# Reordered transfers, transposes and normalisations around the convolution, the mix weights and the end of a two-role decoder kernel

## What was changed

It makes seven moves.

- Role B's fourth token tile is loaded after the third one has landed instead of after the first half weight; the fifth now waits for that half weight.
- In role B's first `glu` phase the reloads of `U4` are no longer issued between the channel tiles, and the row outputs of `u` (`rows_out`) run after the first channel tile of the following phase, on banks 6 and 7 in turn.
- Role B's load into the buffer of its last v weights (a gate weight) is issued after the loads of the first two mix weights.
- Role A: in the first q pass the statistics and scaling of tiles 2 to 4 stand behind the rotation of the first two projections.
- Role A: one more K slot is held after a group's sample projection, and V caches may be fetched once the first group's sample projection is done.
- Role A: the statistics of the third token group move from the first mix iteration to the second, with the normalisations around them.
- Both: for the last token tile the products with `gbc` are made ahead for three of four pieces; the scaling by `r7` is split over ScalarE (two pieces) and VectorE (two).

```diff
     if H:
-        wtok.update({3: t_[0]})
         xload(2)
+        wtok.update({3: xtok[2], 4: t_[0]})
...
-    def v_pass(g, first, slot, mid=nothing):
+    def v_pass(g, first, slot, mid=nothing, keep=False):
...
-        done(('p', O3 + 512 * g))
+        if not keep:
+            done(('p', O3 + 512 * g))
...
     def rows_out(n):
-        S.op('pe', lambda e: e.transpose(out=PS[6][0:NR, 0:128], in_=u2[n % 2][...], identity=identf))
+        rk = PS[6 + n % 2] if H else PS[6]
+        S.op('pe', lambda e: e.transpose(out=rk[0:NR, 0:128], in_=u2[n % 2][...], identity=identf))
...
                 for ti, n4 in seq:          # glu, phase 0 of role B
                     half(ph, ti, n4)
-                    give_back()
                     mm(ti, n4, 1, 6 + n4)
...
-            ks['hold'] = 2 if g else 0
+            ks['hold'] = 3 if g else 0
...
-            while ... and vs['load'] <= vs['mm'] + 5 and have[bat[vs['load']][0]]:
+            while ... and vs['load'] <= vs['mm'] + 5 and (have[bat[vs['load']][0]] or (have[0] and bat[vs['load']][1] is not None)):
...
-        def half(ph, ti, n4):               # role B
-            flush()
         def slot(ph, ti, n4):
+            if ti == 0 and (n4 == 0 or ph == 3):
+                flush()
+                flush()
...
-        glu(pre, mid, slot, half)
+        glu(pre, mid, slot, nothing)
...
         def slot_q0(j):
-            if j < 2:
+            if j == 1:
+                flush()
                 flush()
...
-            tail = v_pass(g, tail, nothing)
+            tail = v_pass(g, tail, nothing, keep=g == 2)
...
+        def ahead0(j):                      # role A
+            if j + 3 < 9:
+                norm_a(j + 3)
+            if j + 2 < 9:
+                norm_b(j + 2)
+        def slot0(j):
+            if j < 2:
+                ahead0(j)
         def pre0(j):
...
-            if j + 3 < 9:
-                norm_a(j + 3)
-            if j + 2 < 9:
-                norm_b(j + 2)
+            if j > 1:
+                ahead0(j)
...
-        tail = q_pass(0, nothing, nothing, pre0)
+        tail = q_pass(0, nothing, slot0, pre0)
...
         w2_load(0)
         w2_load(1)
+        done(('p', O3 + 1024))
         gate(1)
...
         if not H and it == 0:
-            stats_of(2)
-            ln_apply(1, range(3, 5))
+            ln_apply(1, range(3, 6))
         if not H and it == 1:
-            ln_apply(1, range(5, 8))
+            stats_of(2)
+            ln_apply(1, range(6, 8))
...
+    y7 = af(P, 2048, 'y7')
+    def col(ap, j):
+        return ap[:, 512 * j:512 * j + 512]
+    def gm(j):
+        S.op('dve', lambda e: e.tensor_tensor(out=col(y7, j), in0=col(xacc[7], j), in1=col(gbc, j), op=ALU.mult))
     def piece(j):
         late(7)(j)
         S.op('act', ... Square of piece j, accum_out=stt[:, 10 + j:11 + j])
+        if j == 0:
+            gm(0)
...
+    gm(1)
     S.op('dve', lambda e: e.tensor_reduce(out=stt[:, 7:8], in_=stt[:, 10:14], axis=AX.X, op=ALU.add))
     r7 = stat(stt[:, 7:8], 7)
-    for j in range(4):
-        x_ = xacc[7][:, 512 * j:512 * j + 512]
-        S.op('dve', lambda e: e.scalar_tensor_tensor(out=x_, in0=x_, scalar=r7, in1=gbc[:, 512 * j:512 * j + 512], op0=ALU.mult, op1=ALU.mult))
-        S.dma('sp' if j % 2 else 'act', io['y'][896:1024, 512 * j:512 * j + 512], x_)
+    gm(2)
+    for j in (0, 1):
+        S.op('act', lambda e: e.activation(out=col(y7, j), in_=col(y7, j), func=AF.Copy, scale=r7))
+        S.dma('act', col(io['y'][896:1024, :], j), col(y7, j))
+    S.op('dve', lambda e: e.scalar_tensor_tensor(out=col(y7, 3), in0=col(xacc[7], 3), scalar=r7, in1=col(gbc, 3), op0=ALU.mult, op1=ALU.mult))
+    S.dma('sp', col(io['y'][896:1024, :], 3), col(y7, 3))
+    S.op('dve', lambda e: e.tensor_scalar(out=col(y7, 2), in0=col(y7, 2), scalar1=r7, scalar2=None, op0=ALU.mult))
+    S.dma('sp', col(io['y'][896:1024, :], 2), col(y7, 2))
```

More of the change, by code:

```diff
@@ L781, in rows_out @@
         rb_ = rowb[n % 2][0:NR, :]
-        S.op('pe', lambda e: e.transpose(out=PS[6][0:NR, 0:128], in_=u2[n % 2][:, TGG[2][1] - NR:TGG[2][1]], identity=identf))
+        rk = PS[6 + n % 2] if H else PS[6]
+        S.op('pe', lambda e: e.transpose(out=rk[0:NR, 0:128], in_=u2[n % 2][:, TGG[2][1] - NR:TGG[2][1]], identity=identf))
         if not H:
@@ L787, in rows_out @@
             S.op('act', lambda e: e.copy(out=c_[:, :, 0:30], in_=PS[6][:, 128:368].rearrange("p (s r) -> p s r", r=30)))
-        S.op('act', lambda e: e.copy(out=rb_, in_=PS[6][0:NR, 0:128]))
+        S.op('act', lambda e: e.copy(out=rb_, in_=rk[0:NR, 0:128]))
         if H:
@@ L1019, in vfetch @@
         def vfetch():
-            while vs['load'] < len(bat) and vs['load'] <= vs['mm'] + 5 and have[bat[vs['load']][0]]:
+            while vs['load'] < len(bat) and vs['load'] <= vs['mm'] + 5 and (have[bat[vs['load']][0]] or (have[0] and bat[vs['load']][1] is not None)):
                 g, ss, ii = bat[vs['load']]
@@ L1432, in emit_role @@
         if not H and it == 0:
+            ln_apply(1, range(3, 6))
+        if not H and it == 1:
             stats_of(2)
-            ln_apply(1, range(3, 5))
-        if not H and it == 1:
-            ln_apply(1, range(5, 8))
+            ln_apply(1, range(6, 8))
         if not H and it == 2:
```

## The program it belongs to

```python
def decoder_layer(x, pos, u_past, attend, ...):
    h = rms_norm(x, g_mix)
    z = h @ w_in                       # columns: glu | q | k | v | gate_conv | gate_attn
    glu = z[..., :o1] + b_glu
    u = glu[..., :D_CONV] * sigmoid(glu[..., D_CONV:])
    q, k = rope(z[..., o1:o2]), rope(z[..., o2:o3]);  v = z[..., o3:o4]
    gate_conv, gate_attn = sigmoid(z[..., o4:o5]), sigmoid(z[..., o5:])
    # depthwise conv of 31 taps + layer_norm + silu + (w_pw, b_pw); the last 30 rows of u are an output
    conv_out, new_conv = conv_branch(u, u_past, w_dw, b_dw, ln_g, ln_b, w_pw, b_pw)
    o_att, new_k, new_v = attend(q, k, v)
    x = x + (gate_conv * conv_out + gate_attn * (o_att @ w_o_att)) @ w_out
    hf = rms_norm(x, g_ffn)
    return x + (silu(hf @ w_gate) * (hf @ w_up)) @ w_down, new_conv, new_k, new_v
# D_MODEL 2048, D_CONV 1024, FFN_HIDDEN 5632; the output is rms_norm(x, g_final)
```

## Where the time went without the edit

| What | Value |
|---|---|
| time, median of 3 runs | 1976.17 us (1973.55 to 2167.55) |
| the profiled execution's own time | 1975.49 us |
| span of its slowest core (core 1) | 1973.1 us |
| spans of role A (cores 0, 2, 4, 6) | 1955.7, 1956.0, 1954.7, 1956.4 us |
| spans of role B (cores 1, 3, 5, 7) | 1973.1, 1970.3, 1968.3, 1972.8 us |
| TensorE busy on core 1 | 1914.1 us (97%) |
| VectorE, ScalarE busy on core 1 | 643.8 us (33%), 400.1 us (20%) |
| share of TensorE in the chain that ended last | 93% |

### Profiler output for the unedited kernel

One profiled execution on the slowest core, in us unless ns is written; L12 is line 12 of the kernel. 1 busy time (PEld: TensorE's weight loads), 2 busy tenths in 40 slices (PEclk: granted clock), 3 DMA queues, 4 the chain that ended last, 5 costly groups with the idle time before them and its releaser, 6 DMA issues.

```text
span 1973.1 us, 26814 instructions; the slowest of 8 cores (1954.7 to 1973.1 us)
## 1 busy us (share of the span) xinstructions
PE 1914.1 (97%) x10223; PEld 951.2 (48%) x10223; DVE 643.8 (33%) x1032; ACT 400.1 (20%) x641; POOL 128.6 (7%) x135
## 2 busy tenths in 40 slices
PE   4889999999999999999999999999999999999997
PEld 3555545555665344444444444444444444444443
DVE  4334372333321222222243504234152341414026
ACT  4555244122233112211032000000000000000013
POOL 0100000000001010010000000000000000000000
PEclk8989999999999999999999999999999999999999
DMA  8986634433445897566868897775876578664503
GB/s 220 191 213 153 124 51 75 68 65 55 75 75 62 149 116 97 101 109 135 222 80 149 128 150 128 136 114 113 150 128 123 112 128 148 96 109 68 91 17 155
DMA packets 204873, 230.78 MB, mean 117 GB/s; under 512 B 5069, under 2 KB 184253, under 8 KB 199745
## 3 DMA queue, kind: packets, MB, share of 16 engines
q0 software_dynamic: 185904, 127.93, 48.9%
q1 hardware_dynamic: 17010, 56.67, 9.1%
q10 hardware_dynamic: 1824, 44.37, 7.6%
HBM read 339.37 MB, written 61.35 MB: 203 GB/s over the span
## 4 chain that ended last, share of the span: by engine, by line
PE 93%; DMA 4%; DVE 1%; ACT 1%; issue 1%; SPq 0%; POOL 0%; DVEq 0%; POOLq 0%; ACTq 0%
PE ps L202 93%; DMA bb<-w_pw 2%; DMA bW<-w_in 1%; DMA ubd<-bubb 1%; DVE bhb L202 1%; ACT bjunk L202 1%; DMA bxb<-xown 0%; DVE bxacc L202 0%; DVE bdgc L202 0%; ACT bstats L202 0%; SPq L223 0%; POOL bW L223 0%; DVE bu L202 0%; POOLq L236 0%; ACT L202 0%
## 5 line engine op out<-in xcount | busy, mean ns | idle before, releaser
L202 PE MATMUL ps<-bmixT,bHW 128*128 128x512 bf16 x2816 | 609.6, 379 | 0.0
L202 PEld LDWEIGHTS ps<-bmixT,bHW 128*128 128x128 bf16 x2816 | 275.5, 98 | 331.8
L202 PE MATMUL ps<-bhT,bW 128*128 128x512 bf16 (+2 forms) x1792 | 353.4, 358 | 5.3 <-DVE bubb L202 4.8
L202 PE MATMUL ps<-bW,bhT 128*128 128x512 bf16 x1568 | 355.0, 379 | 0.0
L202 PE MATMUL ps<-bHW,baq 128*128 128x512 bf16 x1408 | 305.5, 379 | 0.0
L202 PEld LDWEIGHTS ps<-bhT,bW 128*128 128x128 bf16 x1792 | 178.1, 100 | 171.9 <-issue 14.4
L202 PEld LDWEIGHTS ps<-bW,bhT 128*128 128x128 bf16 x1568 | 178.7, 117 | 138.7 <-issue 1.4
L202 DVE TENSOR_TENSOR bxacc<-ps,bxacc 128x512 f32<-128x512 f32 x320 | 220.3, 691 | 66.9 <-DVE bxacc L202 34.1
L202 DVE TENSOR_TENSOR baq<-ps,bsgb 128x512 bf16<-128x512 f32 x88 | 60.9, 692 | 542.4 <-PE ps L202 542.4
L202 PEld LDWEIGHTS ps<-bHW,baq 128*128 128x128 bf16 x1408 | 137.8, 98 | 166.1
L202 ACT ACTIVATE bsgb<-ps 128x512 f32<-128x512 f32 x88 | 52.7, 599 | 792.6 <-PE ps L202 760.8
(11 more groups left out here) (102 smaller groups left out, 974.9 us busy)
## 6 DMA issues: line engine op xcount, KB each, us to landing
bW<-w_in POOLq DMA_DIRECT2D x42, 1024.0 KB, 15.0
bHW<-w_gate POOLq DMA_DIRECT2D x22, 1024.0 KB, 10.9
bHW<-w_up POOLq DMA_DIRECT2D x22, 1024.0 KB, 17.1
bHW<-w_down POOLq DMA_DIRECT2D x22, 1024.0 KB, 15.0
bU<-ubd SPq DMA_DIRECT2D x32, 258.0 KB, 6.8
bxb<-xhalo SPq DMA_DIRECT2D x8, 1024.0 KB, 10.4
bxb<-xown SPq DMA_DIRECT2D x8, 1024.0 KB, 9.9
bxacc<-xown SPq DMA_DIRECT2D x8, 1024.0 KB, 18.0
```

What stands on the lines that cost most here:

```text
L202: self.q[eng].append(lambda e: getattr(e, meth)(*a, **kw).then_inc(s, 1))
```

## Timing with the edit

Change in run time: -0.36%.

The kernel became slightly faster. Its undisturbed runs took 1967.77 and 1968.42 us, against 1973.55 to 1976.17 us before: a ratio of 0.9964, with a 95% interval of 0.9948 to 0.9981. (Runs in which one die was disturbed are left out throughout: here two of four, which put the plain median at 1999.93 us, and further down one of two with the gate weights first again.) That is about 7 us of the 17.5 that were forecast, and outside the range.

A forecast was written before the change was run, and what follows sets the result against it. The slowest core sets the time, so only TensorE's gaps on role B cores were counted. The terms 4.8 + 5.5 + 4.6 + 1.5 + 1.3, about 17.5 us, led to 1958 us, range 1951 to 1966.

The forecast's parts named there:

- Term 1: Role B's first glu phase: without the early reload, the second channel tile's store goes straight out; about 4.8 us back.
- strongest way to a slower kernel: Half weight 7 us late, and reloads put back by the new order stall the convolution 15 us more; about 1981 us.
- Term 2: Row transposes of u come after an eviction pair, on alternating banks, ending their wait for banks; about 5.5 us back.
- Term 3: Before the mix: the wait for w_pw ends, as mix weights no longer queue behind 2 MB of gate weights; 4.6 us.
- the gate weights have slack: Role B's gate weights can be loaded after the mix weights, being needed only eight iterations later.
- Term 4: Start of role B: the fourth token tile loads once tile 2 has landed, sharing the engines with the half weight; 1.5 us.
- Term 5: At the end: four multiplies in a row become two each on two engines, g products made ahead; about 1.3 us.
- The 17 us in hand: Role A has 17 us in hand and loses waits of its own, so it should not become the end.

## Looking back

### Why the prediction was wrong

The forecast was 1958 us, 17.5 us below the kernel before (its five terms add to 17.7); the changed kernel took about 1968 us, 7 us below it. The direction and the role that sets the end were right, and the small terms for the start and the end came out near. The terms for the two middle stages failed.

**The main cause: two removed waits had another wait right behind them, which the change itself left in place or moved up.** On core 1 TensorE waited 15.2 us in total for the three items that the change was aimed at in the middle stages (the `u` buffer, the mix weight, the banks of the transposes); afterwards it waited 15.4 us for the convolution's reload, the attention output, a ScalarE result and what was left of the banks. The forecast counted each removed wait in full. When the reloads alone were put ahead of the halo tile, the convolution stage became 5.0 us shorter; when the gate weights alone were held until the reciprocals had landed, the attention and mix stage became 4.8 us shorter. With both, role B's mean span fell by 8.8 us and the time to 1962.16 us, where role A sets the end. These 8.8 us, with the 6.5 that the change gave to that span, are 15.2 of the 17.5 forecast.

**Term 1, the store of the second channel tile (forecast 4.8 us).** TensorE waited 4.8 us for a buffer whose store stood in SyncE's queue behind the reload of the first channel tile; the change takes that reload out of its way. The wait went as described. The step that failed is "without the early reload it goes straight out: about 4.8 us back", which puts the cost of a later reload at nothing. That early reload served a convolution 22 us later. With it gone from its place, the reload was issued at 92.8 us, behind a halo tile whose own issue waited for a normalisation, and the convolution, which had moved up from 114.3 to where TensorE arrived at 103.7 us, waited 3.8 us for it (4.2 to 4.7 us on the other role B cores). The forecast did name reloads that stall the convolution, by 15 us, as its strongest way to a slower kernel, but left them out of the sum; they came, smaller. What had to be asked was not whether the reload would be late in the old timetable, but whether it would be in the new one.

**Term 2, the row transposes (forecast 5.5 us).** The transposes that write out rows of `u` waited 5.6 us (of the 5.8 listed) for banks that the token transposes also use; they were put behind an eviction, on banks in turn. Two thirds of that wait stayed or moved: both pairs still waited 0.9 to 1.0 us for the token transposes' eviction, and a ScalarE result behind a halo normalisation held the next transposes for 1.8 us. With term 1 it was to bring 10.3 us; the whole stage became 2.3 us shorter, and 7.3 us with the reloads ahead. What term 2 gave by itself was not measured.

**Term 3, the mix weights (forecast 4.6 us).** TensorE waited 4.6 us for the mix weight w_pw, which stood behind 2 MB of gate weights in GpSimd's queue; the change puts it ahead. The wait vanished, as forecast, and the stage became 1.7 us shorter in one execution and not at all in another with the same load order (776.7 and 778.6 us, against 778.4 before). With the gate weights put first again it took 778.1 us, and the wait for w_pw did not come back. The trace of before already showed what stood behind: the last attention output was done at 653.4 us and the mix weight was there at 652.8. The failed step is that the mix would run through as soon as its weight was there. The forecast's other claim, that the gate weights have slack, was true of them and missed what they do: their 2 MB ran beside the reload of the reciprocals that the attention outputs are multiplied by, which landed 11.9 us after its issue, and in 7.5 us when the gate weights were held back until then. The Trainium skill says in "DMA: Bandwidth & Descriptors", section "Issuing engines are not separate DMA queues", that transfers of all issuing engines run on the same 16 DMA engines and interleave. The traces agree: the load in GpSimd's queue slowed the one in SyncE's, by these 4.4 us.

**Term 4, the fourth token tile (forecast 1.5 us).** The tile is loaded one step sooner, beside the first half weight. The stage up to the transposes of the vectors became 1.6 us shorter in the mean of this execution, and 0.9 us over the five kernels that have the move (70.1 to 71.3 us, against 71.6), so the close hit is partly luck. The forecast cost, a later half weight, was real: the first `glu` matmul came 2.3 us later in the mean of those kernels (3 to 4 us were allowed for), and on core 1 the long wait, now 4.6 us, moved on to the fifth tile.

**Term 5, the end (forecast 1.3 us).** The last stage became 0.9 us shorter. The four multiplies took 2.74 us one after another; now VectorE is through its two after 1.2 us, while ScalarE's second begins 1.3 us after its first, 0.55 us of it idle behind its own store.

**Role A** gained nothing from its own moves (1954.7 to 1956.4 us before, 1954.0 to 1956.6 after). The list of waits shows a like exchange there: on core 0 the 5.6 us wait for its statistics went, and that for the convolution's reload rose from 2.9 to 8.0 us. It cost nothing here, since role B sets the end; role A does set it once role B is below 1958 us. The 17 us in hand that the forecast gave role A were those of one execution: in seven others of the kernel before, its longest core ended 6 to 15 us ahead of role B's.

### What to carry to other kernels

Taking a listed wait away gains time only down to the date at which the next input of the same work is there: before a gain is counted, look up when each of the other inputs arrived, and what they would be waiting for in the timetable that the change makes. A transfer that nobody waits for in the old trace can become the one that is waited for when its consumer moves up 10 us, so its place in the queue should move up with it. And a load with slack of its own can still slow a small transfer on the path, here from 7.5 to 11.9 us: issue it after that one has landed.

### What the runs showed of the hardware

A wait of TensorE can cost more than its length. The windows of core 1 (stretch, length, busy times with instructions, then the granted clock, DMA share and GB/s) show the matmuls behind the 4.84 us wait, before the change:

```profile
106.06:114.29 8.23, 8.23 (x32) 4.01 (x33) 3.23 (x3) 0.00 (x0) 0.00 (x0) 0.63 1.16 234
```

and behind the 3.83 us wait, then in a convolution without a wait, after it:

```profile
107.52:113.57 6.05, 6.05 (x65) 2.45 (x65) 0.00 (x0) 0.69 (x1) 0.00 (x0) 0.58 1.18 281
124.97:128.60 3.63, 3.63 (x66) 1.67 (x66) 0.00 (x0) 0.69 (x1) 0.87 (x1) 1.00 0.95 290
```

At a granted clock of 0.58, near the lower of the two levels (1.2 GHz), the convolution takes 6.1 us; at 1.00, which is 2.4 GHz, it takes 3.7. So the wait of 3.8 us cost 6.3, and the 4.84 us wait before the change cost 7.8, since its 32 matmuls took 8.31 us at 0.63 and the 32 of the same shape before it 5.36 at 1.00. Likewise the gate projection behind the four waits for boT took 9.77 us, at a granted clock of 0.72, instead of 7.07, though none of the four was longer than 1.4 us. Not every wait costs clock: behind the 1.8 us wait for a later reload the same convolution took 3.65 us. The Trainium skill ("TensorE: Matmul & The Clock Gate", section "What's actually happening") puts it that "the default state is throttled, and activity releases the throttle"; the traces agree. Of the 6.6 us that core 1 gained, 4.4 are in TensorE's busy time (1914.1 to 1909.7 us), with the same 10223 matmuls, and 2.2 in its idle time: the waits had changed their names and were a little shorter, and more of the matmuls ran at the full clock (mean granted clock 0.990 instead of 0.988).
